# Tile 0 of a conv and pooling decoder step: the sample convolution on VectorE, the pool_mix merge in place, later loads, lent PSUM banks, later layer norm sums

## The diff under test

- The history of the sample convolution (1.1 MB in four transfers), pool_mix (1 MB) and the pooling history are loaded later: in stage A, at the start of U and at the end of U. Before, half of the history and all of pool_mix were sent for ahead of A, the rest in A.
- The sample convolution goes from 248 TensorE matmuls to VectorE: in eight steps, four channel chunks by one position each, a product with the taps (128 x 1920 elements) and a sum over 30 of the 31 taps, and at the end the last tap and the bias. The steps are spread over U, G and the first columns of G's second half. The sample's layer norm follows later.
- The merge writes its product over the raw weights in the same ring slot, and its two evictions of a pair wait for both matmuls. Scaling of pool_mix on ScalarE moves from the end of A to the end of U.
- The four conv banks join the turn of the projections' banks from the second half of G to the end of O in every tile, and are taken back before the next A.
- In tiles 1 to 3 the layer norm sums move from column 1 of G's second half to column 3, the broadcast from 4 to 5, and the applications two columns back.

The diff, cut (scratch tiles, waits and the bookkeeping of slots left out):

```diff
@@ block_plan @@
-    plan += [("raw", B_PO), ("merge", B_PO)] + wseq(B_GB + 1, 1) + [("raw", B_PO + 1), ("merge", B_PO + 1)]
+    plan += [("raw", B_PO)] + wseq(B_GB + 1, 1) + [("raw", B_PO + 1)]
...
@@ build_nc, tiles @@
-        pmF = pooled[:].rearrange("p c n -> p (c n)").bitcast(F32)
+        pmF = sg32[:, 0:2048]
         pmS = r2s[:].rearrange("p (g k c) -> p g k c", k=2, c=256)
+        sct = xT[1][:, NCH * NS * AWS // 2:NCH * NS * AWS // 2 + 4 * NS * HC]
...
@@ tensor_program @@
+            def lend(banks):
+
+                order.extend(banks)
+
+            def take_back(banks):
+                for b in banks:
+                    assert b not in held
+                    order.remove(b)
...
-                b = 4 + (j % 3 if t == 0 else j % 4)
+                b = 4 + j % 4
                 bank_at["conv", t, j] = b
                 if b in bank_free:
                     q.wait_ge(*bank_free[b])
                 q.wait_ge("dve_a", 8 * t + j + 1)
-                if t == 0:
-                    q.wait_ge("dve_saes", j // 2 + 1)
...
                         m = pe.matmul(psum[b][:, 0:NT], lhsT=dgp[g % 2][:, k - k0, :], rhs=aext[:, j, k:k + NT], start=k == 0, stop=k == ntap - 1)
-                        if t == 0:
-                            if k == ntap - 1:
-                                m.then_inc(s["pe_conv"], 1)
-                            m = pe.matmul(psum[7][:, j * NW:(j + 1) * NW].rearrange("p (n t) -> p n t", t=LS), lhsT=dgp[g % 2][:, k - k0, :],
-                                          rhs=aes[:, j, :, k:k + LS], start=k == 0, stop=k == ntap - 1)
-                        if k == k0 + n - 1 and (t == 0 or k < ntap - 1):
+                        if k == ntap - 1:
+                            m.then_inc(s["pe_conv"], 1)
+                        elif k == k0 + n - 1:
                             m.then_inc(s["pe_diag_free"], 1)
-                        elif t > 0 and k == ntap - 1:
-                            m.then_inc(s["pe_conv"], 1)
...
-            def merge_start(m):
-                src, i = block(("raw", B_PO + m), keep=True)
-                dst = bl.next(("merge", B_PO + m), keep=True)
-                return src, i, dst
-
-            def merge_step(m, src, i, c0):
+            def merge_step(m, src, c0):
...
-                if c0 == 6:
-                    block_free[i] = ("pe_merge", 8 * m + 8)
-                    bl.release(i)
...
             def hook_G10(j):
-                if j == 1:
-                    sln_sum()
-                if j == 3:
-                    sln_bc()
                 if j == 4:
                     ln_sum(0)
+                if j == 7:
+                    sln_sum()
...
             def hook_PO0(j):
                 if j < 2:
                     merge_hook(1, 4 + 2 * j)
+                if j == 2:
+                    sln_bc()
...
             stage_G(0, 0, hook_G00)
+            lend((4, 5, 6, 7))
             stage_G(0, 1, hook_G10)
...
                 def hook_G1(j):
                     if j == 0:
                         nb["n3"] = norm_bc("n3", t - 1)
-                    if j == 1:
-                        ln_sum(t)
                     if j == 3:
                         give(nb["n3"], "dve_y", 8 * (t - 1) + 8)
-                    if j == 4:
+                        ln_sum(t)
+                    if j == 5:
                         lb[t] = ln_bc(t)
 
                 def hook_PO(j):
-                    if j == 3:
+                    if j == 5:
                         give(lb[t], "dve_ltn", 8 * t + 8)
 
+                take_back((4, 5, 6, 7))
                 stage_A(t, hook_A)
                 stage_F(t - 1)
                 stage_U(t, hook_U)
                 stage_G(t, 0, lambda j: None)
+                lend((4, 5, 6, 7))
                 stage_G(t, 1, hook_G1)
...
@@ vector_program @@
+            def s_window(hf):
+
+                for b in (2 * hf, 2 * hf + 1):
+                    q.wait_ge("dve_sa", b + 1)
+                    q.wait_ge(f"in_sh{b}", 16)
+                    dve.tensor_copy(out=aes[:, 2 * b:2 * b + 2, :, HC:HC + LS],
+                                    in_=a32[:, 2 * b * NW:(2 * b + 2) * NW].rearrange("p (c n t) -> p c n t", c=2, t=LS)).then_inc(s["dve_saes"], 1)
+
+            def s_conv(u):
+
+                hf, tt = divmod(u, 4)
+                cc = slice(4 * hf, 4 * hf + 4)
+                o = sct.rearrange("p (c n k) -> p c n k", n=NS, k=HC)
+                q.wait_ge("in_cw", 16)
+                q.wait_ge("dve_saes", 2 * hf + 2)
+                step(dve.tensor_tensor(out=o, in0=aes[:, cc, :, tt:tt + HC], in1=cw[:, cc, 0:HC].unsqueeze(2).to_broadcast([128, 4, NS, HC]), op=ALU.mult))
+                step(dve.tensor_reduce(out=v4(cfs[:])[:, cc, :, tt], in_=o, op=ALU.add, axis=AX.X))
+
+            def s_conv_end():
+
+                q.wait_ge("in_vec", 16)
+                o = sct[:, 0:NCH * NW].rearrange("p (c n) -> p c n", n=NW)
+                step(dve.tensor_tensor(out=v4(o), in0=aes[:, :, :, HC:HC + LS], in1=cw[:, :, HC:CW].unsqueeze(3).to_broadcast([128, NCH, NS, LS]), op=ALU.mult))
+                step(dve.tensor_tensor(out=cfs[:], in0=cfs[:], in1=o, op=ALU.add))
+                dve.tensor_tensor(out=cfs[:], in0=cfs[:], in1=vecs[:, CONV_B, :].unsqueeze(2).to_broadcast([128, NCH, NW]),
+                                  op=ALU.add).then_inc(s["dve_scf"], 1)
...
             def merge_step(m, dst, c):
 
                 q.wait_ge("pe_merge", 8 * m + c + 1)
-                q.wait_ge(*block_free[dst - RING])
                 dve.tensor_copy(out=ring[dst % RING][:, c * 512:(c + 1) * 512], in_=psum[bank_at["mg", m, c]][:, 0:512]).then_inc(s["dve_merge"], 1)
...
                 if j == 3:
                     mod_half(SC2, 0)
+                if j == 4:
+                    s_window(0)
+                if j in (4, 6):
+                    s_conv(j // 2 - 2)
                 if j == 7:
                     mod_half(SC2, 1)
...
             def hook_G00(j):
+                if j == 2:
+                    s_window(1)
+                if j in (0, 2, 5):
+                    s_conv(2 + (0, 2, 5).index(j))
                 if j == 3:
-
-                    q.wait_ge("in_vec", 16)
-                    q.wait_ge("pe_diag_free", 32)
-                    dve.tensor_tensor(out=cfs[:], in0=psv(psum[7]), in1=vecs[:, CONV_B, :].unsqueeze(2).to_broadcast([128, NCH, NW]),
-                                      op=ALU.add).then_inc(s["dve_scf"], 1)
                     mod_half(SH2, 0)
...
             def hook_G10(j):
-                if j == 1:
-                    sln_stats()
+                if j < 3:
+                    s_conv(5 + j)
                 if j == 2:
                     s_pool()
                 if j == 3:
-                    sln_apply()
+                    s_conv_end()
                 if j == 4:
                     ln_stats(0)
+                if j == 7:
+                    sln_stats()
...
+                if j == 3:
+                    sln_apply()
...
                     if j < 4:
                         norm_apply("n3", t - 1, 2 * j, 2 * j + 2)
-                    if j == 1:
+                    if j == 3:
                         ln_stats(t)
-                    if 4 <= j:
-                        ln_apply(t, j - 4)
+                    if 6 <= j:
+                        ln_apply(t, j - 6)
 
                 def hook_PO(j):
-                    if j < 4:
-                        ln_apply(t, j + 4)
+                    if j < 6:
+                        ln_apply(t, j + 2)
...
@@ scalar_program @@
             def merge_step(m, dst, c):
 
-                q.wait_ge("pe_merge", 8 * m + c + 1)
-                q.wait_ge(*block_free[dst - RING])
+                q.wait_ge("pe_merge", 8 * m + c + 2)
                 act.activation(out=ring[dst % RING][:, c * 512:(c + 1) * 512], in_=psum[bank_at["mg", m, c]][:, 0:512], func=AF.Copy).then_inc(s["act_merge"], 1)
...
                 if j == 7:
+                    conv0(3)
+
+            def hook_U0(j):
+                if j == 3:
+                    conv0(4)
+                if j == 7:
+                    conv0(5)
                     q.wait_ge("in_pm", 16)
                     q.wait_ge("in_psc", 16)
                     for g in range(4):
                         for eh in range(2):
                             act.activation(out=pmS[:, g, eh, :], in_=pmF[:, (g * 2 + eh) * 256:(g * 2 + eh + 1) * 256], func=AF.Copy,
                                            scale=psc[:, 2 * g + eh:2 * g + eh + 1]).then_inc(s["act_pmS"], 1)
-                    conv0(3)
-
-            def hook_U0(j):
-                if j == 3:
-                    conv0(4)
-                if j == 7:
-                    conv0(5)
+                    q.wait_ge("act_pmS", 8)
...
             def hook_G10(j):
-                if j == 1:
+                if j == 4:
                     sln_sq()
+                    ln_stats(0)
+                if j == 7:
```

(115 more changed lines are left out.)

## The program it belongs to

```python
# prompt: (8, 2048, 1024), one sequence per core; sample: (128, 4, 1024), 16 sequences per core
h = (_rms(x) * (1.0 + sc1) + sh1).astype(dt)
a_val, a_gate, u, ga, gb = split(h @ w_in)
a = a_val * jax.nn.sigmoid(a_gate)
a_ext = jnp.concatenate([conv_hist, a], axis=1)           # 30 rows of history
conv = depthwise_conv(a_ext, conv_w) + conv_b             # 31 taps
cn = layer_norm(conv) * ln_g + ln_b
o_a = jax.nn.silu(cn) @ w_conv_out
# trailing means over 2, 4, 8, 16 rows, minus u, in four channel groups of 256
pm = jnp.einsum('ntgc,gcd->ntgd', pg, pool_mix).reshape(n, t, D_POOL) * pool_scale
o_b = pm @ w_pool_out
m = jax.nn.sigmoid(ga) * o_a + jax.nn.sigmoid(gb) * o_b
x = x + g1 * (m @ w_out)
h2 = _rms(x) * (1.0 + sc2) + sh2
x = x + g2 * (jnp.square(jax.nn.relu(h2 @ w_ff1)) @ w_ff2)
```

## Where the time went without the edit

| what | value |
|---|---|
| time, median of 3 runs | 1237.47 us (1234.85 to 1261.88) |
| profiled execution, its own time | 1238.35 us |
| its span on the slowest core | 1236.8 us |
| TensorE matmuls busy | 1123.6 us, 91% |
| VectorE busy | 666.7 us, 54% |
| ScalarE busy | 521.8 us, 42% |
| GpSimd busy | 464.5 us, 38% |
| mean granted TensorE clock, this core | 0.964 |
| TensorE's share of the chain of work that ended last | 76% |
| diagonal matmuls of the convolution, prompt (x440) | 111.9 us busy |
| sample matmuls of the convolution, tile 0 (x248) | 50.4 us busy |

### One profiled run, no edit

One profiled execution on the slowest core, in us unless ns is written; L12 is line 12 of the kernel. 1 busy time (PEld: TensorE's weight loads), 2 busy tenths in 40 slices (PEclk: granted clock), 3 DMA queues, 4 the chain that ended last, 5 costly groups with the idle time before them and its releaser, 6 DMA issues.

```text
span 1236.8 us, 19429 instructions; the slowest of 8 cores (1226.3 to 1236.8 us)
## 1 busy us (share of the span) xinstructions
PE 1123.6 (91%) x6514; PEld 540.2 (44%) x6514; DVE 666.7 (54%) x1064; ACT 521.8 (42%) x984; POOL 464.5 (38%) x413
## 2 busy tenths in 40 slices
PE   1598998689999999888999999899999998979995
PEld 0354554334455555433444444444444444424442
DVE  0310214346687777544699687455997885430002
ACT  3134783243546413433546314435464134146500
POOL 5124636156213236636312337474122355420011
PEclk9998998799999999898999999899999999979998
DMA  9997687379889999784788787673798544423421
GB/s 178 199 174 124 109 163 128 80 192 197 158 156 158 179 194 183 228 193 148 172 183 174 173 187 224 221 224 107 168 264 216 173 150 175 150 89 136 152 86 68
DMA packets 40640, 205.13 MB, mean 166 GB/s; under 512 B 4016, under 2 KB 4400, under 8 KB 26544
## 3 DMA queue, kind: packets, MB, share of 16 engines
q0 software_dynamic: 20160, 76.62, 40.5%
q1 hardware_dynamic: 20384, 127.28, 30.3%
HBM read 237.58 MB, written 45.34 MB: 229 GB/s over the span
## 4 chain that ended last, share of the span: by engine, by line
PE 76%; DVE 5%; DMA 5%; POOL 5%; ACT 4%; issue 4%; POOLq 0%; DVEq 0%; SPq 0%; ACTq 0%
PE ps L680 18%; PE ps L701 18%; PE ps L448 6%; PE ps L588 6%; PE ps L657 4%; PE ps L538 4%; PE ps L566 4%; PE ps L533 4%; PE ps L636 3%; DMA ring<-wblk 2%; DMA xT<-xin 2%; PE ps L613 2%; POOL accN L1678 2%; ACT dgp L1363 2%; PE ps L519 1%
## 5 line engine op out<-in xcount | busy, mean ns | idle before, releaser
L1005 DVE SCALAR_TENSOR_TENSOR ps<-aext,cw_sb,ps 128x512 f32<-128x512 bf16 x552 | 368.8, 750 | 5.0 <-PE ps L448 4.8
L680 PE MATMUL ps<-s_t,ring 128*128 128x512 bf16 x1024 | 231.4, 382 | 3.3 <-ACT s_t L1340 1.9
L701 PE MATMUL ps<-r2f,ring 128*128 128x512 bf16 x1024 | 223.1, 379 | 0.0
L1678 POOL TENSOR_TENSOR accN<-accN,tq 128x512 f32<-128x512 f32 x84 | 107.2, 1277 | 265.4 <-ACT tq L1323 253.0
L680 PEld LDWEIGHTS ps<-s_t,ring 128*128 128x128 bf16 x1024 | 98.6, 98 | 122.2 <-issue 10.1
L1654 POOL DMA_DIRECT2D ring<-wblk x72 | 52.8, 735 | 263.4 <-PE ps L680 76.7
L701 PEld LDWEIGHTS ps<-r2f,ring 128*128 128x128 bf16 x1024 | 99.7, 98 | 119.2
L1323 ACT ACTIVATE tq<-xT 128x512 f32<-128x512 f32 x84 | 52.1, 627 | 221.3 <-DVE xT L1143 184.7
L588 PE MATMUL ps<-h,ring 128*128 128x512 bf16 x512 | 127.0, 406 | 12.9 <-DVE modT L909 3.7
L448 PE MATMUL ps<-aext,dgp 128*128 128x512 bf16 x440 | 111.9, 386 | 4.8 <-POOL dgp L1688 4.2
L1491 ACT ACTIVATE ps<-ps 128x512 f32<-128x512 f32 x128 | 74.7, 584 | 84.7 <-PE ps L680 84.7
(11 more groups left out here) (159 smaller groups left out, 1374.0 us busy)
## 6 DMA issues: line engine op xcount, KB each, us to landing
ring<-wblk POOLq DMA_DIRECT2D x72, 1024.0 KB, 13.9
ring<-wscr SPq DMA_DIRECT2D x68, 1024.0 KB, 6.2
wscr<-ring SPq DMA_DIRECT2D x32, 1024.0 KB, 10.8
xT<-xin SPq DMA_DIRECT2D x8, 1024.0 KB, 13.0
yo<-xT SPq DMA_DIRECT2D x12, 512.0 KB, 3.2
yo<-xT SPq DMA_DIRECT2D x8, 256.0 KB, 2.2
ncs_old<-sconv SPq DMA_DIRECT2D x1, 1664.0 KB, 18.3
xT<-shist POOLq DMA_DIRECT2D x4, 272.0 KB, 35.8
```

The source lines that it names most:

```text
L680: m = pe.matmul(psum[b][:, 0:NT], lhsT=wcol(slot, k, jj), rhs=s_t[:, k, :], start=k == 0, stop=k == 7)
L701: m = pe.matmul(psum[b][:, 0:NT], lhsT=slot[:, k * 128:(k + 1) * 128], rhs=r2f[:, k * 512:(k + 1) * 512], start=k == 0, stop=k == 31)
L1005: dve.scalar_tensor_tensor(out=ps[:, 0:NT], in0=aext[:, j, k:k + NT], scalar=cw[:, j, k:k + 1], in1=ps[:, 0:NT], op0=ALU.mult, op1=ALU.add ...
L1678: pool.tensor_tensor(out=accN[:, :], in0=accN[:, :], in1=tq[i % 2][:, :], op=ALU.add).then_inc(s["pool_acc"], 1)
```

## Expected

The prediction took TensorE, busy 91% of the span, to set the pace, with most idle stretches in tile 0. Its terms, 6 + 7 + 12 + 4 - 3 = 26 us, turned 1237 into 1211 us, range 1194 to 1231.

## Measured

Faster: a run takes 1.3% less time than it did.

| kernel | time, median | ratio to the kernel before, 95% interval |
|---|---|---|
| before | 1236.87 us | 1 |
| with the whole change | 1222.69 us | 0.9872 (0.9848 to 0.9896) |

One execution of the changed kernel, and one of the kernel of the last experiment, fell into a slower state of the chip (1391 and 1382 us); the ratios leave them out, the medians do not. The profiled execution took 1223.25 us, its span on the slowest core 1221.7 us (1236.8 before).

A forecast was written before the change was run, and what follows sets the result against it.

The forecast's parts named there:

- loads: Ahead of stage A: about 2 MB less asked of the DMA, so first weight blocks come earlier; gain 6 us.
- sample convolution: Convolutions on TensorE: 248 matmul pairs at 0.26 us become single ones at 0.215; 11 us, counted as 7.
- second half of G: Tile 0, second column to PO: eight banks and later sample norm take half of 25 us of waits; 12 us.
- later sums: Tiles 1 to 3: 9.6 us of waiting for layer norm sums go, later outputs press on CO; gain 4 us.
- the scaling: Scaling pool_mix between two convolutions on ScalarE costs perhaps 3 us.
- The 41 us of the forecast: VectorE's added work: sixteen passes over 1920 elements at 2.6 us each, 41 us in all.

The follow-up runs named there:

- the last experiment: The changed kernel with ScalarE's squares of the next tile and GpSimd's additions moved behind the last layer norm outputs in tiles 1 and 2: 1215.71 us, ratio 0.9797.

## Looking back

### Why the prediction was right in direction and too large in size

The forecast was 1211 us, 26 us less; measured were 1222.69 us, 14 less. The time lies in the range of 1194 to 1231, but faster by over 2%, which had the larger chance (0.50 against 0.46), did not come. The sum had five terms: loads, sample convolution, second half of G, later sums, and the scaling against them.

**The main cause: four more PSUM banks in tile 0.** The forecast gave the second half of G in tile 0, from its second column on, 12 us, for eight banks and the later sample norm; it was 14.4 (from 49.8 to 35.4). The mechanism was right, and the banks alone carry the result: the kernel before, with nothing changed but the four conv banks lent to the turn of the projections, took 1225.45 us (ratio 0.9881, 0.9818 to 0.9944), next to 0.9872 for the whole change, and the changed kernel without the lending took 1244.16 us, 21 us more than with it. With lending alone the half stage went from 55.6 to 39.5 us and TensorE's waits in it from 15.5 to 5.2; the granted clock rose from 0.75 to 0.83. The Trainium skill, page "Perfetto Trace Analysis", section Matmuls, says that independent groups of matmuls should rotate through different banks so that evictions overlap the next matmuls; the trace agrees: with four banks in turn a column waited 3.3 us for the eviction of a product it didn't read, and with eight that wait is gone.

**The step that failed: the sample convolution as a gain of 7 us.** The forecast took it from TensorE's side, as the price of 248 small matmuls. That price was right (0.215 us for each tap after, 0.26 for each pair before), but the move as a whole brings nothing. In the changed kernel with its loads at their old places, the sample convolution on VectorE gave 1224.44 us and on TensorE 1221.60. With the steps on VectorE TensorE was 6.6 us ahead at G's first half and lost 9.8 us up to PO: three steps of 4.3 us, and the sample's pooling behind them, kept the evictions of the merge (pool_mix times w_pool_out) waiting, and TensorE stood 6.4 us for one of them. The forecast had seen the steps there, and took them into the 12 us of the half stage; what it had wrong is the net of the move, counted as 7 us.

**A cost that the sum left out: PO and CO of tile 0 give back 7.5 us.** The changed kernel is 20.4 us ahead of the kernel before at the start of PO and 12.9 at the start of tile 1. The forecast counted the later sample norm as a gain of G's second half and had no term for where it goes. It goes to PO: ScalarE's square root for it, with two table loads of 1.28 us, stands ahead of a merge eviction for which TensorE waits 4.1 us. By the medians of the cores PO takes 24 us in every kernel with the later norm and eight banks, also with the sample convolution on TensorE, and 17.4 with lending alone. How much of the 6.6 us is the norm and how much the merge in place was not run apart.

The cost of one of VectorE's sixteen passes over 1920 elements, 2.6 us by elements from a pass of 512, was too high: it is 2.15 us. The Trainium skill, page "VectorE: DVE Perf Modes", section on the perf-mode tier table, gives 2293 ns for a tensor_tensor of 2048 fp32 elements and no faster mode for tensor_reduce; by elements that is an estimate of 2.15 us for 1920, and the trace agrees for both operations. The 41 us of the forecast were 35.3 (18.1 and 17.2 us for eight each).

**The scaling of pool_mix between two convolutions, a loss of 3 us:** right mechanism, and somewhat too small. ScalarE spent 3.3 us on it, and TensorE waited 4.8 us for diagonals right behind. With the sample convolution on TensorE and the scaling in its new place the first half of G took 38.5 us, and 34.3 with lending alone, where the scaling is in its old one.

**The loads, 6 us.** Too large: A starts 3.4 us earlier, and with the early loads alone put back the kernel took 1224.44 us, 1.8 us more, which is not clear of the uncertainty. The forecast counted on the waits of A's projections for weights, 6.1 us. Of these only 4.7 us stood ahead of A, and that wait is 5.0 us after; A starts earlier because the wait for weights before it (of the modulation) fell from 8.4 to 5.0 us. Also, what no longer goes ahead of A is 1.5 MB (half of the history and pool_mix), not 2.

**The later sums, 4 us.** Right in mechanism and size: with the layer norm sums of tiles 1 to 3 put back the kernel took 1225.83 us, 3.1 us more. By the medians of the cores they gain 4.1 us in each G, 12.2 in all and more than the 9.6 us of waits, since the clock stays up; CO gives 5.3 and 3.7 us back in tiles 1 and 2. In tile 1 the outputs stand behind the squares of the next tile, and with those moved behind them the changed kernel took 1215.71 us.

The parts do not add up one by one, as the banks are worth more in the changed order: 21 us there, 14.4 in the order of before. All the rest of the change together is worth about nothing where tile 0 has eight banks (ratios of 0.9881 without and 0.9872 with it, whose intervals overlap), and costs some 6 us where it has four (1244.16 against 1238.35 us). The merge in place, the late scaling and the later sample norm were not run alone. Together they cost some 4 us in tile 0: with them, and the sample convolution on TensorE, tile 1 begins 11.4 us earlier than before, with lending alone 15.5 (medians of the eight cores, one execution each). What lending brings in tiles 1 to 3 was not run.

Another 2.8 us of the lead at the last F2 (17.9 us) are lost by the end of the span. The matmuls of the last norm's sum begin 17.9 us earlier than before but take 1.84 instead of 1.02 us, its last step on VectorE begins 17.1 us earlier, and the last stores take 4.0 instead of 2.2 us to land.

### What to carry to other kernels

When a matmul waits for an engine whose product it doesn't read, look for its PSUM bank: count the banks in turn before moving work between engines, and let banks of a stage that is over join. Banks that join at the end of the turn don't help the first columns (here 3.7 us stayed); putting them first was not tried. Work moved off TensorE is free only where the receiving engine, which works in a fixed order, has no eviction behind it that TensorE needs soon. Work moved out of one stage goes to another: ask what stands in the queues there. A wait removed early in a tile can come back at a later queue, as it did here in CO; putting work that can stall, here squares of a tile that is still loading, behind what is needed first brought 7 us.

### What was not expected of the hardware

- A 128x64 matmul behind one of 512 columns with the same weights added 0.045 us in the pace (0.26 against 0.215), while its row shows 0.20 us busy: 50.4 us busy in tile 0 stood for 11 us of TensorE's time.
- The clock made gaps dearer. In tile 2 before, a wait of 3.2 us for the layer norm sums was followed by 24 matmuls in 8.24 us, where 24 took 5.34 us some microseconds later at the upper level. With the sums moved this G takes 33.0 us on every core, and with only them put back 37.0 to 39.9: 4 to 7 us for 3.2 us of waiting.
- VectorE's small operations with two inputs in SBUF took far longer at times in which GpSimd was adding: one of 128x15 elements, 0.17 us otherwise, has a row of 7.85 us before, from 188.81 us on, while GpSimd worked without a gap from 189.08 to 196.6 us, and one of 2.59 us after, from 142.84 to 145.43, while GpSimd added from 142.89 to 145.38. That GpSimd's work is the cause is read from this coincidence alone.
